# The next norm's mean square from running sums, and the first dense group of each stage by k tile

### Which function is being tuned?

```python
for l in range(2):
    h = rms_norm(x, g_pre_mix[l]) * (1 + sc_mix) + sh_mix
    y = mixer(h, ...)                                   # ends in @ w_out
    x = x + gt_mix * rms_norm(y, g_post_mix[l])
    h = rms_norm(x, g_pre_mlp[l]) * (1 + sc_mlp) + sh_mlp
    f = square(relu(h @ w_ff1[l])) @ w_ff2[l]
    x = x + gt_mlp * rms_norm(f, g_post_mlp[l])
h = rms_norm(x, pre_g) * (1 + sc) + sh                  # second block: q, k, v, ... = h @ w_in
...
```

### What was edited?

With u = g * y and r the reciprocal root of y's norm, the new x is x + r u, and the sum of its squares is sum(x^2) + 2 r sum(x u) + r^2 sum(u^2). The kernel keeps sum(x^2) in `x_sum` (for the mixers it goes to DRAM and back, as x does), and gathers sum(x u) and sum(u^2) tile by tile while y is made: ScalarE has one more square per tile, VectorE one multiplication and two additions. After the last tile TensorE sums over the partitions (`norm_sums`), ScalarE makes r, VectorE combines the sums, ScalarE makes the next reciprocal root; new x and h are then made in one loop (`next_norm`). The first group of each dense stage behind a norm takes k outermost: four output tiles get k tile 0, then k tile 1, and so on, with both weight blocks taken up front (`gemm_by_k`). Layer 0's mixer keeps its norm, but has the new group order too. Bank holds move, and the second block's first four rotations come after the group instead of inside it. The core of the diff:

```diff
+            def gemm_by_k(key, group, kt, rhs, bank, drained):          # TensorE
+                tiles = [4 * group + m for m in range(4)]
+                ps = [banks.take(bank(n), drained(n)) for n in tiles]
+                feed.both(key, group)
+                gemv_products()
+                for k in range(kt):
+                    blk = (key, group, k // 4)
+                    t = slot_of[blk]
+                    if k % 4 == 0:
+                        block_ready(blk)
+                    hi, lo, ready = rhs(k)
+                    pe.wait_ge(*ready)
+                    for m in range(4):
+                        mm = three(ps[m][:, :], t, 512 * (k % 4) + P * m, hi, lo, k == 0, k == kt - 1)
...
+                feed.one()
...
+            def norm_sums(c):                                           # TensorE
+                yy = banks.fix(("yy", c), 6, (res_prod, (c, DT - 1)))
+                pe.wait_ge(*sq_added.at(c, "post", DT - 2))
+                pe.e.matmul(yy[:, :], ones[:, :], ssum[:, :], start=True, stop=False)
+                pe.wait_ge(*squared.at(c, "post", DT - 1))
+                pe.e.matmul(yy[:, :], ones[:, :], sq_ring[(DT - 1) % 2][:, :], start=False, stop=True).then_inc(
+                    full.mark("yy", c), 1)
+                uu = banks.fix(("uu", c), 7, (h_tmp, (AFTER[c], DT - 1)))
+                xu = banks.take(("xu", c), (x_new, (c, DT - 1)))
+                pe.wait_ge(*xu_step.at(c, DT - 1, "add"))
+                pe.e.matmul(xu[:, :], ones[:, :], xu_sum[:, :], start=True, stop=True).then_inc(
+                    banks.close(("xu", c)), 1)
+                pe.wait_ge(*uu_added.at(c, DT - 1))
+                pe.e.matmul(uu[:, :], ones[:, :], uu_sum[:, :], start=True, stop=True).then_inc(full.mark("uu", c), 1)
+                feed.prefetch()
...
+            def gemm_by_k(key, group, kt, evac=None, pump=None):        # ScalarE; the others alike
+                feed.both(key, group)
+                feed.one()
+                for m in range(4):
+                    if evac:
+                        evac(4 * group + m)
...
+            def finish_norm(c):                                         # ScalarE
+                act.e.preload_act_table_set(LN_EXP)
+                for bank, key, src in (("yy", (c, "post"), banks.of["yy", c]), ("uu", (AFTER[c],), x_sum)):
+                    dst = banks.of[bank, c]
...
+                    act.e.activation(dst[:, :], src[:, :], ACT.Ln, bias=eps_col, scale=1.0 / D).then_inc(
+                        rstd_ln.mark(*key), 1)
+                    act.wait_ge(*rstd_ln.at(*key))
+                    if bank == "yy":
+                        act.e.activation(sq_ring[0][:, :], dst[:, :], ACT.Exp, scale=-0.5).then_inc(
+                            rstd_copy.mark(c), 1)
+                    act.e.activation(dst[:, :], dst[:, :], ACT.Exp, scale=-0.5).then_inc(rstd_ready.mark(*key), 1)
+                    if bank == "yy":
+                        feed.prefetch()
...
-                finish_square(c)
+                finish_norm(c)
                 c = f"mlp{l}"
-                mean_square(c)
                 modulate(c, mod[l][:, 24:32])
...
+            def add_uu(c, n):                                           # VectorE
+                if n == 0:
+                    return
...
+                dve.e.tensor_tensor(uu_sum[:, :], uu_sum[:, :], uu_ring[n % 2][:, :], ALU.add).then_inc(
+                    uu_added.mark(c, n), 1)
+
+            def add_xu(c, n, ready, gain, old):
...
+                dst = xu_tmp if n else xu_sum
+                dve.e.scalar_tensor_tensor(dst[:, :], y[n][:, :], gain[:, n:n + 1], old, ALU.mult, ALU.mult).then_inc(
+                    xu_step.mark(c, n), 1)
+                if n:
+                    dve.wait_ge(*xu_step.at(c, n))
+                    dve.e.tensor_tensor(xu_sum[:, :], xu_sum[:, :], xu_tmp[:, :], ALU.add).then_inc(
+                        xu_step.mark(c, n, "add"), 1)
+
+            def next_norm(c, gain, old, sum_old, s, sh):
+                to = AFTER[c]
+                r1, xu, r2 = banks.of["yy", c], banks.of["xu", c], banks.of["uu", c]
+                v = sum_tmp[:, :]
...
+                dve.e.tensor_tensor(v, r2[:, :], sq_ring[0][:, :], ALU.mult).then_inc(sum_step.mark(c, 0), 1)
...
+                dve.e.scalar_tensor_tensor(v, xu[:, :], 2.0, v, ALU.mult, ALU.add).then_inc(sum_step.mark(c, 1), 1)
...
+                dve.e.tensor_tensor(v, v, r1[:, :], ALU.mult).then_inc(sum_step.mark(c, 2), 1)
...
+                dve.e.tensor_tensor(v, v, sum_old, ALU.add).then_inc(sum_step.mark(c, 3), 1)
...
+                dve.e.tensor_scalar(x_sum[:, :], v, 0.0, None, ALU.max).then_inc(sum_step.mark(c, "sum"), 1)
+
+                def new_x(n):
...
+                    dve.e.scalar_tensor_tensor(xu[:, :], y[n][:, :], gain[:, n:n + 1], r1[:, :], ALU.mult,
+                                               ALU.mult).then_inc(res_prod.mark(c, n), 1)
+                    dve.wait_ge(*res_prod.at(c, n))
+                    dve.e.tensor_tensor(x[n], xu[:, :], old(n), ALU.add).then_inc(x_new.mark(c, n), 1)
+
+                new_x(0)
+                new_x(1)
+                dve.wait_ge(*rstd_ready.at(to))
+                for n in range(DT):
...
+                    dve.e.scalar_tensor_tensor(mod_tmp[n % 4][:, :], x[n], s[:, n:n + 1], r2[:, :], ALU.mult,
+                                               ALU.mult).then_inc(h_tmp.mark(to, n), 1)
+                    if n + 2 < DT:
+                        new_x(n + 2)
+                    dve.wait_ge(*h_hi_ready.at(to, n))
+                    dve.e.scalar_tensor_tensor(h_lo[n][:, :], mod_tmp[n % 4][:, :], sh[:, n:n + 1],
+                                               h_hi[n][:, :].bitcast(F32), ALU.add, ALU.subtract).then_inc(
+                        h_ready.mark(to, n), 1)
```

More of the change, by code:

```diff
@@ L46 @@
 MLP_ORDER = ("up0", "up1", "down0", "up2", "down1", "up3", "down2", "down3")
+AFTER = {"mix0": "mlp0", "mlp0": "mix1", "mix1": "mlp1", "mlp1": "second"}
 BEFORE = {"mix0": "in", "mlp0": "mix0", "mix1": "mlp0", "mlp1": "mix1", "second": "mlp1"}
@@ L363, in build @@
         rstd_ln, rstd_ready = signal("rstd_ln"), signal("rstd_ready")
+        sum_spilled, sum_back = signal("x_sum_spilled", 16), signal("x_sum_back", 16)
+        uu_squared, uu_added, xu_step = signal("uu_squared"), signal("uu_added"), signal("xu_step")
+        rstd_copy = signal("rstd_copy")
+        sum_kept, sum_step = signal("x_sum_kept"), signal("x_sum_step")
         col_step, res_prod = signal("column_step"), signal("residual_product")
@@ L434, in take, with fix @@
                 return psum[i]
+            def fix(self, key, i, drained):
+                assert i not in self.open.values()
+                if self.ends[i] is not None:
+                    before, which = self.ends[i]
+                    pe.wait_ge(*before.at(*which))
+                self.ends[i], self.open[key], self.of[key] = drained, i, psum[i]
+                return psum[i]
             def hold(self, key, i):
@@ L473, in need, with one @@
                 self.ready.remove(key)
+                while self.next < len(plan) and not self.ready:
+                    self.step()
+            def one(self):
                 while self.next < len(plan) and not self.ready:
@@ L625, in gemm @@
                     pass
+            def gemm_by_k(key, group, kt, rhs, bank, drained):
[12 more added lines that the diff above has]
+                        mm = three(ps[m][:, :], t, 512 * (k % 4) + P * m, hi, lo, k == 0, k == kt - 1)
+                        if k == kt - 1:
+                            mm.then_inc(full.mark(*bank(tiles[m])), 1)
+                    if k == 3:
+                        read_by[blk] = block_read, blk
+                        mm.then_inc(block_read.mark(*blk), 1)
+                read_by[blk] = full, bank(tiles[3])
+                for n in tiles:
+                    banks.release(bank(n))
+                feed.one()
             def h_tile(c):
@@ L656, in finish_square, with sums_free @@
                     banks.close(("sum_square", c)), 1)
+            def norm_sums(c):
[13 more added lines that the diff above has]
+                feed.prefetch()
+            def sums_free(c):
+                for key in ("yy", "uu"):
+                    banks.release((key, BEFORE[c]))
             def head(l, hd, step):
@@ L723, in layer @@
                 c = f"mix{l}"
-                if l:
-                    mean_square(c)
                 h = h_tile(c)
-                for u in range(2):
-                    banks.hold(("conv", l, u), 6 + u)
                 for pair in range(4):
-                    gemm(f"glu{l}{pair}", 0, DT, h,
+                    if pair == 1:
+                        if l:
+                            sums_free(c)
+                        for u in range(2):
+                            banks.hold(("conv", l, u), 6 + u)
+                    (gemm if pair else gemm_by_k)(
```

(114 more changed lines are left out.)

67 lines of the change are left out of this document (41 added, 26 removed).

### What does the profiler show before the change?

How to read it: one execution, slowest core, us unless ns; L and a number is a source line. 1 busy time by engine, 2 the same in 40 slices (tenths; PEclk the granted TensorE clock), 3 DMA queues, 4 the chain that set the end, 5 groups by cost and what they waited for, 6 DMA issues and landing times.

```text
span 2670.1 us, 28692 instructions
## 1 busy us (share of the span) xinstructions
PE 2423.8 (91%) x11181; PEld 1855.1 (69%) x11181; DVE 1001.9 (38%) x1872; ACT 1008.6 (38%) x1651; POOL 1116.2 (42%) x616
## 2 busy tenths in 40 slices
PE   5999879899999989987989999987997888999997
PEld 2777647577777758764756777775786666888886
DVE  1678852131112169985213111215211582203322
ACT  2335564333223232556434331324222573322223
POOL 1347724433434534872443343452432322444443
PEclk7999989899999989998989999998998998999998
DMA  6544301244453333220123343332222111343331
GB/s 208 197 158 150 103 1 48 95 158 158 165 178 131 95 96 91 87 69 7 48 95 107 130 135 134 102 88 87 64 63 62 48 25 33 102 129 100 89 101 48
DMA packets 166678, 265.72 MB, mean 100 GB/s; under 512 B 28304, under 2 KB 52368, under 8 KB 166544
## 3 DMA queue, kind: packets, MB, share of 16 engines
q1 hardware_dynamic: 158192, 249.54, 29.5%
q10 hardware_dynamic: 8352, 14.35, 1.6%
HBM read 255.46 MB, written 8.39 MB: 99 GB/s over the span
## 4 chain that ended last, share of the span: by engine, by line
PE 77%; DVE 10%; ACT 6%; POOL 3%; issue 2%; DMA 1%; SPq 0%; DVEq 0%; ACTq 0%
PE bank L571 23%; PE bank L573 22%; PE bank L572 22%; DVE bank L1751 3%; DVE acc L1777 2%; PE bank L541 2%; DVE y L1656 1%; POOL w_lo L2122 1%; PE bank L860 1%; PE bank L699 1%; POOL conv_acc L2168 1%; PE bank L846 1%; DVE x_all L1650 1%; PE bank L553 1%; PE bank L836 1%
## 5 line engine op out<-in xcount | busy, mean ns | idle before, releaser
L2122 POOL TENSOR_TENSOR w_lo<-w_raw,w_hi 128x1024 fp32r<-128x1024 f32 x344 | 815.1, 2392 | 1057.5 <-ACT w_hi L1043 1057.0
L571 PE MATMUL bank<-h_hi,w_lo 128*128 128x512 f32 x1728 | 699.1, 405 | 67.0 <-POOL w_lo L2122 39.1
L572 PE MATMUL bank<-h_lo,w_hi 128*128 128x512 f32 x1728 | 681.1, 394 | 0.0
L573 PE MATMUL bank<-h_hi,w_hi 128*128 128x512 f32 x1728 | 681.0, 394 | 0.0
L1043 ACT ACTIVATE w_hi<-w_raw 128x1024 fp32r<-128x1024 f32 x344 | 341.6, 1040 | 840.0 <-PE bank L573 813.0
L571 PEld LDWEIGHTS bank<-h_hi,w_lo 128*128 128x128 f32 x1728 | 328.7, 190 | 191.4 <-issue 115.3
L573 PEld LDWEIGHTS bank<-h_hi,w_hi 128*128 128x128 f32 x1728 | 329.2, 191 | 71.4
L572 PEld LDWEIGHTS bank<-h_lo,w_hi 128*128 128x128 f32 x1728 | 329.9, 191 | 66.3 <-issue 3.1
L1751 DVE SCALAR_TENSOR_TENSOR bank<-a_pad,params,bank 128x512 f32<-128x512 f32 x406 | 275.8, 748 | 1.9
L571 PE MATMUL bank<-f_hi,w_lo 128*128 128x512 f32 x512 | 202.2, 395 | 7.7 <-DVE columns L1596 7.7
L573 PE MATMUL bank<-f_hi,w_hi 128*128 128x512 f32 x512 | 200.2, 391 | 0.0
(11 more groups left out here) (287 smaller groups left out, 3235.0 us busy)
## 6 DMA issues: line engine op xcount, KB each, us to landing
w_raw<-in_w_ff SPq DMA_DIRECT2D x128, 512.0 KB, 4.3
w_raw<-in_w_in SPq DMA_DIRECT2D x112, 512.0 KB, 3.7
w_raw<-in_w_ada SPq DMA_DIRECT2D x96, 512.0 KB, 4.7
w_raw<-in_w_in SPq DMA_DIRECT2D x64, 256.0 KB, 3.1
w_raw<-in_w_out SPq DMA_DIRECT2D x32, 512.0 KB, 3.8
w_raw<-in_w_mod SPq DMA_DIRECT2D x24, 512.0 KB, 5.6
x_spill<-x_all ACTq DMA_DIRECT2D x3, 2048.0 KB, 10.6
x_old<-x_spill ACTq DMA_DIRECT2D x2, 2048.0 KB, 9.2
```

The lines of the kernel that those rows point to most:

```text
L571: pe.e.matmul(ps, w_lo[t][:, c0:c0 + P], hi, start=first, stop=False, skip_group_check=True)
L572: pe.e.matmul(ps, w_hi[t][:, c0:c0 + P], lo, start=False, stop=False, skip_group_check=True)
L573: return pe.e.matmul(ps, w_hi[t][:, c0:c0 + P], hi, start=False, stop=last, skip_group_check=True)
L2122: pool.e.tensor_tensor(w_lo[t][:, place], raw[s][:, 0:size], w_hi[t][:, place].bitcast(F32), ALU.subtract).then_inc(raw_free[s], 1)
```

### What were the times without the change?

| | |
|---|---|
| time, median of 3 | 2661.18 us (2659.67 to 2664.2) |
| the profiled execution: its time, its span | 2671.69 us, 2670.1 us |
| mean granted TensorE clock | 0.943 of full speed |
| TensorE matmul busy | 2423.8 us (91%) |
| VectorE, ScalarE, GpSimd busy | 1001.9, 1008.6, 1116.2 us |
| chain that ended last: PE, DVE, ACT, POOL | 77%, 10%, 6%, 3% |
| last dense product to first dense product: ahead of MLP 0, mixer 1, MLP 1, second block | 27.7, 28.0, 27.6, 27.1 us |

### Faster or slower?

The kernel now needs 0.81% more time.

| | before | after |
|---|---|---|
| time, median | 2662.64 us (4 runs) | 2683.24 us (4 runs, 2676.78 to 2686.94) |
| ratio | | 1.0081, 95% interval 1.0064 to 1.0098 |
| profiled execution: time, span | 2671.69, 2670.1 us | 2681.41, 2680.0 us |
| matmul busy | 2423.8 us | 2409.2 us |
| VectorE busy | 1001.9 us | 1114.8 us |

The change made the kernel 20.6 us slower. The profiled execution of before lies 9 us above its median, so the two traces show some 10 us of the 20.6. A single stage length is good to some 3 to 5 us: the heads of layer 0's mixer, the part between its last product with xc and its first with a, which no edit touches, take 99.5 to 102.3 us in the seven traces of this case, and MLP 1 behind its last up product 284.8 to 289.9.

A forecast was written before the change was run, and what follows sets the result against it. TensorE was taken to bound the kernel, the change acting in its gaps between stages: 11 us (layer 1's mixer) plus 9 (second block) minus 1 (MLPs) gave 19 off 2661, so 2642 us, range 2624 to 2656.

The forecast's parts named there:

- Layer 0's mixer stays: Layer 0's mixer: its time was to stay as before, with no term in the sum.
- 0 to 1 us lost for each MLP: Both MLPs: late split of second weight block idles TensorE about 10 us, lower-clock restart; 0 to 1 us lost each.
- 11 and 9 us: First group ends about 11 us earlier ahead of layer 1's mixer, about 9 ahead of the second block, rotations coming later.
- The pace of h, some 3 us a tile: h tiles behind each gap: VectorE takes some 3 us each instead of 1.33, nearly hidden by the k order.
- The strongest other side: At gaps: VectorE's sums collide with GpSimd, y late, MLP restarts lose 5 us or more; 2668 us, chance of slower 0.06.

### Why was the prediction wrong?

The forecast was 2642 us (2624 to 2656), 19 less than before; the change measured 2683.2 against 2662.6, 20.6 more (ratio 1.0081, 1.0064 to 1.0098). The sum was thus off by some 40 us. Two prices that were measured one at a time are about as large together: 20.3 us for modulation products that the new group order moves, and 20.6 us for VectorE's sums while y is made. The forecast had both at nothing. No run undoes both at once.

**The main cause of the slower time** is that the k order takes both weight blocks up front and leaves the modulation block that follows the second of them until after the group; by output tile its products were done within the group. In layer 0's mixer and in MLP 0 its products then come a group late, its buffers in the ring of four load buffers stay taken, and the next modulation load is issued only afterwards: TensorE stands 5.4 us for it in each place, then does the products and the next trios (a dense product's three matmuls) at the lower clock. Moving just these products behind k tile 3, inside the group, brought the kernel from 2683.2 to 2662.9 us, the time of before. Going by output tile in the stages with modulation blocks brought 2658.2.

**"Layer 0's mixer stays": wrong.** This step looked at the norm alone, which is unchanged there, and passed over the new group order. That mixer took 447.2 us instead of 440.8, and with its first group by output tile again 441.7, with the same norm. These totals understate it: the heads in its later part happened to take 99.5 us in the trace of after and 102.3 in that of before, and they take either length in the other runs, whatever the order. Its first 192 trios, ahead of the heads, took 162.9 us instead of 153.0; in the other runs they took 163.1 and 164.1 with the k order as it was, and 153.8 to 154.2 by output tile or with the products moved. So some 10 us were lost where the forecast had none.

**"0 to 1 us lost for each MLP": right in its mechanism, wrong in its bounds.** The forecast said that the second weight block would be split behind the eight h tiles, that TensorE would idle about 10 us and restart at the lower clock. It idled 10.1 and 9.2 us. From the last product of the stage before to the end of the first group there were 53.0 us in MLP 0 (54.5 before) and 53.1 in MLP 1 (53.3 before). So the gap's 10 us were lost there, as forecast. What failed is that the account stopped at the first group: behind it the rest of MLP 0's first four groups took 86.6 us instead of 75.5, by the modulation load. With the products moved inside the group they took 79.2. MLP 1, which has half as many modulation blocks, has no such wait; the 13.6 us that it lost are 9.3 in its first group, which its gap had gained, and some 4 behind it, for which no cause was found and which are within the spread between traces.

**"11 and 9 us" ahead of layer 1's mixer and the second block: mis-sized.** The first h was put 15 to 18 us behind the last product. Ahead of the MLPs it came 17.9 and 18.6 us behind, but here 23.6 and 24.4. The forecast left VectorE's three sums for each y tile out of this time. They have both operands in SBUF: ahead of layer 1's mixer one took 2.63 us instead of 0.75 while GpSimd was splitting weights, others about 1.7 beside GpSimd's additions of squares, and the last y was made 5.8 us after the start of the last product. A step of the new chain behind it waited another 2.2 us for a split (it took 2.87 instead of 0.69). With the sums cut to 8 of 512 columns the last y came 1.3 us behind, the two gaps were 18.5 and 18.6 us, all four fell by some 18 us together, and the kernel took 2662.6 us. To the end of the first group the forecast's 11 was 5.4 (52.5 to 47.1 us). The second block was 9.4 us ahead there, as forecast, but the rotations that were moved behind the group still had to be done: from the group's end to the next product there were 17.6 us instead of 11.3. With its gap the second block gained some 4 us.

**The pace of h, some 3 us a tile: right.** The h tiles came 2.7 us apart, and the k order hides it: layer 1's first group took 23.6 us, 24.1 before. Its two weight blocks were ready in time, as forecast, and it has no hole.

**The strongest other side** named VectorE's collisions and late MLP restarts at 2668 us. Both are in the trace, and the sums with their collisions are about half of what the forecast missed; the modulation loads, the other half, stood in no sentence. A kernel with layer 0's mixer by output tile, and with the MLPs' second weight block and modulation products moved into the gap, took 2637.2 us, 0.9904 of before (0.9873 to 0.9936). It keeps what the gaps give, some 26 us. That it lies near the forecast's 2642 is luck: with their gaps, layer 1's mixer and the second block gain 6.3 and 1.9 us there instead of 11 and 9, and the two MLPs, which the forecast had at a small loss, 10.8 and 8.0.

The two traces differ by 10.6 us from the first dense product to the last, where the medians differ by 20.6, because the profiled execution of before was a long one. Which stages hold the rest is open; the times of the runs above do not depend on it.

### What carries over to other kernels?

When a loop order is changed, follow every operation that was interleaved with the old order, and the buffers it frees: an in-order ring passes a product that comes a group late on to a load, and from there to another group. A gap that shrinks is worth only what the next resource allows, so ask which data the engine needs second, third and fourth, and when each is ready. Work put on an idle engine should be priced with the operands it shares with a busy neighbour, and at the last tile, where there is no time left to hide it.

### What did the runs show of the hardware?

VectorE's steps with both operands in SBUF waited out GpSimd's weight splits, and those with one operand in PSUM did not. In the trace of the changed kernel the step that adds x_sum (sum(x^2), ahead of layer 1's mixer) took 2.87 us from 957.74, and GpSimd's timeline has a pair of splits until 960.06:

```profile
955.41 4.65 POOL L2326 TENSOR_TENSOR w_lo<-w_raw,w_hi 128x1024 fp32r<-128x1024 f32 x2 [7.40 <-ACT w_hi L1116]
```

The step just ahead of it (957.02, one operand in a PSUM bank) took 0.69 us beside the same splits. So it is over the whole trace: the 48 steps that make y from a bank took 0.67 to 0.69 us, 19 of them beside a split, and the sums with xu_tmp, both operands in SBUF, 2.4 us on average in the six that ran beside one. A step with a single operand, in SBUF, can wait too: the last step on x_sum took 2.44 us beside a split ahead of the second block and 0.43 in the other three gaps. The Trainium skill, SBUF — State Buffer, section "SBUF: two separate sides", says that VectorE and GpSimd share a port pair by an exclusive lock, which a VectorE step with two SBUF inputs needs against a GpSimd instruction that reads SBUF, and for which the loser waits out the whole instruction of the other. The trace agrees: 960.61 us, the end of the long step, is 0.55 behind the end of the splits, and a free step takes 0.69.

The hole of 5.4 us that TensorE stood for a modulation load in MLP 0 cost about 8: the granted clock was 1.00 ahead of it, 0.88 over it and 0.50 right behind it, where the products took 0.87 us more and three trios 3.86 us instead of 2.04. The holes of 10.1 and 9.2 us, where the second weight block of an MLP was late, cost a like restart: three trios of 1.28 to 1.42 us behind the first, two of 1.42 and 1.28 behind the second.
